# Decoder step on one core: the in-projection stage rearranged (A_V and A_G tiles alternate, convolution taps in pairs, a 24-row sample outer product, other places for norms and gates)

## The diff under test

- The tiles of A_V and A_G alternate in the weight stream, so a gated pair is complete after two tiles, and the width-31 convolution starts after tile 4 instead of tile 8. Its taps run on pairs of channel tiles (62 steps of two instructions), dealt out by a count for each tile from 4 to 34, instead of two taps on all four channel tiles behind each of the tiles 8 to 23.
- The sample group's outer product k v is made by matmuls over 24 rows of rounded parts (high, low, high against high, high, low), where it was a matmul in full float32 over 8 rows; `vd_v` gets two buffers in `mh`, and the diagonal form for the next head is made earlier.
- In `hooks`, reading a head's new state moves to a tile later than the VectorE work that makes it; the layernorm of A moves from tiles 25 to 31 to tiles 38 to 43.
- Four wide reciprocals on VectorE go: the head norm becomes Ln and Exp on ScalarE, and the recurrence's factor is made from the square of `a` on ScalarE. The bias of convolution C goes into its first tap, and tiles 36 to 39 are multiplied as they are taken.
- The out-projection consumes D, A, C, B in this order instead of A, D, C, B, and its wait ahead of the second four blocks asks for two low parts instead of three. The squares for the second rmsnorm move to ScalarE.

```diff
-OUT_ROWS = [0, 1, 2, 3, 12, 13, 14, 15, 8, 9, 10, 11, 4, 5, 6, 7]
+IN_TILES = [(g, m) for m in range(4) for g in (A_V, A_G)] + [(g, m) for g in IN_ORDER[2:] for m in range(4)]
+
+OUT_ROWS = [12, 13, 14, 15, 0, 1, 2, 3, 8, 9, 10, 11, 4, 5, 6, 7]
...
-        vd_v = flat(u)[0:B, 0:B * CH].rearrange("p (b v) -> p b v", b=B)
...
+        vd_v = [spare(mh, t, B * CH).rearrange("p (b v) -> p b v", b=B) for t in (8, 12)]
+        kv_parts = spare(ml, 8, 2 * HEADS * P).rearrange("p (c h d) -> p c h d", c=2, h=HEADS)
+        kv_rows = flat(cg)[:, 0:2 * HEADS * KV_ROWS].rearrange("p (c h r) -> p c h r", c=2, h=HEADS)
+        kv_hi = spare(ml, 12, 2 * HEADS * P).rearrange("p (c h d) -> p c h d", c=2, h=HEADS)
...
                 def h_kv8():
                     on("scored", l)
-                    act.activation(kv8[:, :, :, :], bank[0:B, 6:8, :].rearrange("p c (h d) -> p c h d", h=HEADS), ACT.Copy)\
-                        .then_inc(S["kv8_ready"].sem, 1)
+                    act.activation(kv_hi, bank[0:KV_ROWS, 6:8, :].rearrange("p c (h d) -> p c h d", h=HEADS), ACT.Copy)
+                    for c in range(2):
+                        i = act.activation(kv8[:, c, :, :], bank[0:KV_ROWS, 6 + c, :].rearrange("p (h d) -> p h d", h=HEADS),
+                                           ACT.Copy, scale=low_row[c])
+                    i.then_inc(S["kv8_ready"].sem, 1)
...
                 def h_ostd():
                     on("o_sums", l)
-                    i = act.activation(e[:, :, :], bank[:, 4:8, 0:T], ACT.Sqrt, scale=1.0 / CH, bias=eps_t)
-                    i.then_inc(S["o_std"].sem, 1)
+                    act.activation(e[:, :, :], bank[:, 4:8, 0:T], ACT.Ln, scale=1.0 / CH, bias=eps_t).then_inc(S["o_ln"].sem, 1)
+                    on("o_ln", l)
+                    act.activation(e[:, :, :], e[:, :, :], ACT.Exp, scale=-0.5).then_inc(S["o_rs"].sem, 1)
...
                     for m in range(4):
                         i = act.activation(e[:, m, :], q[:, m, :], ACT.Tanh, scale=sp[:, 6, m:m + 1])
                     i.then_inc(S["t_tanh"].sem, 1)
+                    on("t_tanh", l)
+                    on("a_exp", l)
+                    act.activation(q[:, :, :], ag[:, :, :], ACT.Square).then_inc(S["a_sq"].sem, 1)
...
+                    if kk % 4 == 3:
+                        n = kk // 4
+                        if n:
+                            on("x_added", l, n)
+                        else:
+                            on("mix_lo", l, 3)
+                        act.activation(e[:, :, :], x[:, kk - 3:kk + 1, :], ACT.Square).then_inc(S["x_sq"].sem, 1)
...
-                    for b0, src in ((6, k), (7, v)):
+                    for b0 in (6, 7):
                         for h in range(HEADS):
-                            i = pe.transpose(bank[0:B, b0, h * P:(h + 1) * P], src[:, h, SEQ:T], ident)
+                            i = pe.transpose(bank[0:KV_ROWS, b0, h * P:(h + 1) * P],
+                                             kv_rows[:, b0 - 6, h, :], ident)
...
-                        i = pe.matmul(bank[:, 4 + c, :], kv8[:, 0, h, :],
-                                      vd_v[:, 4 * c:4 * c + 4, :].rearrange("p b v -> p (b v)"), start=True, stop=True)
+                        i = pe.matmul(bank[:, 4 + c, :], kv_parts[:, 0, h, :],
+                                      vd_v[h % 2][:, 4 * c:4 * c + 4, :].rearrange("p b v -> p (b v)"), start=True, stop=True)
...
-                hooks = {20: [turn_kv], 21: [scores], 22: [chunk_states], 24: [outputs],
-                         25: [lambda: outer(0), column_sums(av, "conv_a", "ln_mean")],
-                         26: [lambda: read_state(0), lambda: outer(1)], 27: [lambda: read_state(1)],
-                         28: [column_sums(e, "ln_sq", "ln_var"), lambda: outer(2)],
-                         29: [lambda: read_state(2), lambda: outer(3)],
-                         31: [lambda: read_state(3)], 32: [head_sums],
-                         34: [gates(0, "o_std", "ga")], 35: [gates(1, "r_sig", "gx")]}
+                hooks = {20: [turn_kv], 21: [scores], 23: [chunk_states], 25: [outputs],
+                         27: [lambda: outer(0)], 28: [lambda: read_state(0), lambda: outer(1)], 29: [lambda: read_state(1)],
+                         30: [lambda: outer(2)], 31: [lambda: read_state(2), lambda: outer(3)], 32: [lambda: read_state(3)],
+                         34: [head_sums], 35: [gates(0, "o_ln", "ga")], 36: [gates(1, "r_sig", "gx")],
+                         38: [column_sums(av, "conv_a", "ln_mean")], 40: [column_sums(dg, "ln_sq", "ln_var")]}
...
                     if kk in (0, 4, 8):
-                        on("mix_lo", l, {0: 1, 4: 3, 8: 2}[kk])
+                        on("mix_lo", l, {0: 1, 4: 2, 8: 3}[kk])
...
-                def conv_a(n):
+                pairs = [0] * 12 + [0, 1] * 19 + [1] * 12
+                taps_done, undrained = [0, 0], set()
+
+                def conv_a(count):
+
                     def f():
-                        i = taps(av, u, lambda m, j: pw("wa", m, j), WA, range(2 * n, min(2 * n + 2, WA)))
-                        if n == 15:
-                            i.then_inc(S["conv_a"].sem, 1)
+                        for _ in range(min(count, 2 * WA - sum(taps_done))):
+                            pair = pairs[sum(taps_done)]
+                            n = taps_done[pair]
+                            if pair in undrained:
+                                dve.drain()
+                                undrained.clear()
+                            for m in (2 * pair, 2 * pair + 1):
+                                if n == 0:
+                                    dve.tensor_scalar(av[:, m, 0:SEQ], u[:, m, 0:SEQ], pw("wa", m, WA - 1), None, ALU.mult)
+                                else:
+                                    stt(av[:, m, n:SEQ], u[:, m, 0:SEQ - n], pw("wa", m, WA - 1 - n), av[:, m, n:SEQ],
+                                        ALU.mult, ALU.add)
+                            undrained.add(pair)
+                            taps_done[pair] += 1
+                        if sum(taps_done) == 2 * WA:
+                            dve.drain().then_inc(S["conv_a"].sem, 1)
...
                 def keys():
+                    for c, src in ((0, k), (1, v)):
+                        dve.tensor_copy(kv_rows[:, c, :, :].rearrange("p h (r b) -> p h r b", b=B),
+                                        src[:, :, SEQ:T].unsqueeze(2).broadcast_to([P, HEADS, 3, B]))
...
+                def kv_split():
+
+                    on("kv8_ready", l)
+                    for c in range(2):
+                        stt(kv_parts[:, c, :, :], kv_hi[:, c, :, :].bitcast(F32), high_row[c], kv8[:, c, :, :], ALU.mult, ALU.add)
+
                 def v_diag(h):
-                    if h:
-                        on("outer", l, h)
-                    else:
-                        on("kv8_ready", l)
-                    tt(vd_v, kv8[:, 1, h, :].unsqueeze(1).broadcast_to([B, B, CH]),
-                       batch_t.unsqueeze(2).broadcast_to([B, B, CH]), ALU.mult).then_inc(S["v_diag"].sem, 1)
+                    def f():
+                        if h > 1:
+                            on("outer", l, h - 1)
+                        elif h == 0:
+                            dve.drain()
+                        tt(vd_v[h % 2], kv_parts[:, 1, h, :].bitcast(F32).unsqueeze(1).broadcast_to([KV_ROWS, B, CH]),
+                           batch_t.unsqueeze(2).broadcast_to([KV_ROWS, B, CH]), ALU.mult).then_inc(S["v_diag"].sem, 1)
+                    return f
...
                 def s_new(h):
                     def f():
                         on("outer", l, h + 1)
-                        if h < HEADS - 1:
-                            v_diag(h + 1)
                         dve.wait_ge(s_loaded[h % 2], l * 32 + (h // 2) * 16 + 16)
...
                 def head_norm():
-                    on("o_std", l)
                     on("dg_silu", l)
                     tt(v[:, :, :], v[:, :, :], dg[:, :, :], ALU.mult)
-                    dve.reciprocal(e[:, 0:2, :], e[:, 0:2, :])
 
                 def head_norm_rest():
-                    dve.reciprocal(e[:, 2:4, :], e[:, 2:4, :])
+                    on("o_rs", l)
                     dve.drain()
                     tt(v[:, :, :], v[:, :, :], e[:, :, :], ALU.mult).then_inc(S["yd"].sem, 1)
...
                 def b_square():
 
                     on("t_tanh", l)
-                    dve.tensor_scalar(q[:, :, :], e[:, :, :], 1.0, None, ALU.add)
-                    dve.drain()
-                    dve.reciprocal(q[:, 0:2, :], q[:, 0:2, :])
-
-                def b_square_rest():
-                    dve.reciprocal(q[:, 2:4, :], q[:, 2:4, :])
-                    dve.drain()
-                    stt(q[:, :, :], e[:, :, :], 2.0, q[:, :, :], ALU.mult, ALU.mult)
+                    on("a_sq", l)
+                    stt(q[:, :, :], q[:, :, :], 1.0, e[:, :, :], ALU.add, ALU.mult)
```

(148 more changed lines are left out.)

4 lines of the change are left out of this document (2 added, 2 removed).

## The computation

```python
h = rmsnorm(x, g_mix)
a_v, a_g, b_b, b_c, b_x, c_g, c_x, d_q, d_k, d_v, d_g = split(h @ w_in, 11)          # 2048 -> 11 * 512
y_a = silu(layernorm(causal_dwconv(a_v * sigmoid(a_g), conv_a, w_conv_a)))           # width 31
y_b = b_b * causal_dwconv(b_c * b_x, conv_b, w_conv_b)                               # width 3
xr  = causal_dwconv(c_x, conv_c, w_conv_c) + b_conv_c                                # width 4
y_c = rglru(xr, r, i, lru_lambda, lru_h) * gelu(c_g)     # r, i: sigmoid of per-head matmuls of xr; a scan over time
q, k = rope(d_q), rope(d_k) * 128 ** -0.5
o, s = retention(q, k, d_v, ret_s)    # chunks of 128; per sample token and head: s = gamma * s + outer(k, v), o = q @ s
y_d = silu(d_g) * (o * rsqrt(mean(o * o) + EPS))
x = x + concat(y_a, y_b, y_c, y_d) @ w_out
h2 = rmsnorm(x, g_ffn)
x = x + (silu(causal_dwconv(h2 @ w_ffn_gate)) * (h2 @ w_ffn_up)) @ w_ffn_down
```

## The kernel as it stood

| | before |
|---|---|
| time, median of 3 (lowest, highest) | 2437.76 us (2436.48, 2439.02) |
| the profiled execution: time, span | 2436.67 us, 2434.9 us |
| TensorE matmul busy | 2342.9 us, 96% of the span, 18842 instructions |
| VectorE busy | 1663.8 us, 68%, 2612 instructions |
| ScalarE busy | 983.9 us, 40%, 1074 instructions |
| chain that ended last | TensorE 86%, VectorE 9%, VectorE's queue 3%, ScalarE 1% |
| mean granted TensorE clock | 0.979 of full speed |

### Its profile

The page is one execution under the profiler, slowest core; times in us unless marked ns, Lnnn a source line. Parts: engine busy times, 40 slices in busy tenths (PEclk is TensorE's granted clock), DMA queues, the critical chain, the costliest instruction groups (busy, mean ns, idle before and its releaser), DMA issues.

```text
span 2434.9 us, 44179 instructions
## 1 busy us (share of the span) xinstructions
PE 2342.9 (96%) x18842; PEld 2319.8 (95%) x18842; DVE 1663.8 (68%) x2612; ACT 983.9 (40%) x1074; POOL 0.2 (0%) x4
## 2 busy tenths in 40 slices
PE   7998989999999999999999899899999999999996
PEld 7987989999999999999999889899999999999996
DVE  7895676666666666666779937766666666666665
ACT  5332544444344334443453326344334433333442
POOL 0000000000000000000000000000000000000000
PEclk9998999999999999999999979999999999999998
DMA  7544446555555555555564434555555555555551
GB/s 262 180 156 138 150 136 205 179 189 169 189 182 180 184 184 183 181 171 189 178 204 162 164 121 157 168 182 181 184 185 181 173 181 188 182 178 190 182 182 72
DMA packets 118948, 426.06 MB, mean 175 GB/s; under 512 B 15456, under 2 KB 15712, under 8 KB 118752
## 3 DMA queue, kind: packets, MB, share of 16 engines
q1 hardware_dynamic: 111312, 405.80, 50.4%
q10 hardware_dynamic: 7440, 17.44, 2.0%
HBM read 413.71 MB, written 9.48 MB: 174 GB/s over the span
## 4 chain that ended last, share of the span: by engine, by line
PE 86%; DVE 9%; DVEq 3%; ACT 1%; issue 1%; DMA 0%; ACTq 0%
PE bank L501 28%; PE bank L502 28%; PE bank L503 27%; DVE av L738 3%; DVE wl L711 2%; DVEq L739 1%; PE bank L620 1%; DVEq L896 1%; PE bank L613 1%; PE bank L631 0%; PE bank L648 0%; DVE q L948 0%; DVE q L951 0%; ACT xh L231 0%; DVE x L1129 0%
## 5 line engine op out<-in xcount | busy, mean ns | idle before, releaser
L227 ACT ACTIVATE wh<-raw 128x1024 fp32r<-128x1024 f32 x768 | 812.9, 1062 | 1304.2 <-PE bank L503 1282.0
L501 PE MATMUL bank<-xh,wh 128*128 128x264 f32 x4224 | 1215.5, 288 | 39.2 <-DVE wl L711 39.2
L502 PE MATMUL bank<-xl,wh 128*128 128x264 f32 x4224 | 1207.3, 286 | 0.0
L503 PE MATMUL bank<-xh,wl 128*128 128x264 f32 x4224 | 1206.1, 286 | 0.0
L711 DVE TENSOR_TENSOR wl<-raw,wh 128x1024 fp32r<-128x1024 f32 x768 | 916.9, 1220 | 34.3 <-ACT wh L227 7.9
L501 PEld LDWEIGHTS bank<-xh,wh 128*128 128x128 f32 x4224 | 806.7, 191 | 48.7 <-DVE wl L711 29.6
L502 PEld LDWEIGHTS bank<-xl,wh 128*128 128x128 f32 x4224 | 807.0, 191 | 0.4
L503 PEld LDWEIGHTS bank<-xh,wl 128*128 128x128 f32 x4224 | 802.7, 190 | 0.0
L501 PE MATMUL bank<-mh,wh 128*128 128x264 f32 x1920 | 547.2, 285 | 8.6 <-DVE ml L1074 5.3
L502 PE MATMUL bank<-ml,wh 128*128 128x264 f32 x1920 | 547.0, 285 | 0.0
L503 PE MATMUL bank<-mh,wl 128*128 128x264 f32 x1920 | 544.4, 284 | 0.0
(11 more groups left out here) (183 smaller groups left out, 717.0 us busy)
## 6 DMA issues: line engine op xcount, KB each, us to landing
raw<-in_weights SPq DMA_DIRECT2D x768, 512.0 KB, 4.1
x<-in_x_in SPq DMA_DIRECT2D x4, 528.0 KB, 6.2
out_y<-x ACTq DMA_DIRECT2D x4, 528.0 KB, 2.7
s_own<-in_ret_state ACTq DMA_DIRECT2D x4, 512.0 KB, 5.8
k<-in_ret_state ACTq DMA_DIRECT2D x4, 512.0 KB, 4.5
out_new_ret_sample<-s_own ACTq DMA_DIRECT2D x4, 512.0 KB, 3.3
out_new_ret_sample<-k ACTq DMA_DIRECT2D x4, 512.0 KB, 4.6
dg<-in_ffn_state ACTq DMA_DIRECT2D x2, 528.0 KB, 3.7
```

Source lines behind the costliest of these rows:

```text
L227: act.activation(wh[:, i, :], raw[:, i, :], ACT.Copy).then_inc(hi_made, 1)
L501: pe.matmul(out, w_hi, rh, start=first, stop=False)
L502: pe.matmul(out, w_hi, rl, start=False, stop=False)
L503: return pe.matmul(out, w_lo, rh, start=False, stop=last)
```

## Forecast, written ahead of the run

TensorE was taken to bound the kernel. Gains of 11 + 10 + 9 + 5 = 35 us, less 3 for new waits, give 32 per layer; twice that is 64, plus about 4 in the first layer: 2370 us, range 2340 to 2400.

## On the chip

Run time went down by 2.8%.

The changed kernel takes 2369.47 us (median of four, 2368.62 to 2369.92) against 2438.08 us before (median of four), a ratio of 0.9717 with a 95% interval of 0.9705 to 0.9729. That is 68.6 us less, a mean of 34.3 us in each layer. The two layers gain nearly alike: ScalarE issues the first load for the second layer at these times (start us, us, engine, line, operation), before and after, so the first layer is 32.3 us shorter and all behind it 35.0 us.

A forecast was written before the change was run, and what follows sets the result against it.

The forecast's parts named there:

- Spreading the taps and dropping reciprocals takes away 11 of 14.1 us of waits for low parts: Second layer, convolution taps on full VectorE: TensorE's 14.1 us of waits for low parts shrink by about 11 us.
- Reading the state one tile later removes 10.3 us of stops: Second layer, new sample state: TensorE's two stops, 10.3 us together, all go when it is read one tile later.
- 9 us of low clock come back, since the stops lead into it: Around the sample-state stops, clock at 0.74 and 0.67 for 40 us: 9 us expected back in the layer.
- Four outer products give about 5 us: Sample group's outer product, four heads: 1.91 us each becomes an estimated 0.5 us, about 5 us gained.
- 3 us for new waits at the entry of the out-projection: Out-projection entry: 3 us taken off the gain, since A's layernorm ends just ahead, on the VectorE that runs the scan.
- About 4 us more in the first layer: First layer: its longer stretch was to give about 4 us beyond the gain of each layer.
- The other side: Out-projection entry: A's chain meets the scan, some 35 us more per layer, clock halved, about 2445 us; slower given 0.05.

## Looking back

### Why the prediction was right, and which of its terms were off

The prediction was 2370 us by a sum of 32 us in each layer and about 4 more in the first; measured were 2369.5 us, a mean of 34.3 us in each layer. The main cause is that three kinds of lost TensorE time went, each priced by undoing it alone in the changed kernel: the stops for the sample state with the low clock behind them (27.7 us in both layers), the waits while the convolution's taps run, most of them for the low parts of the weights (20.8 us), and the float32 outer product (14.3 us). Undone together they bring 64.9 of the 68.6 us back, to 2434.4 us.

The traces of these kernels say where the time goes. The table gives, in us, what each profiled execution has above that of the changed kernel: its span, the waits of TensorE, and the price of the low clock (busy us of TensorE times the share of the clock that is missing, summed over stretches of 0.5 us; 14.9 us in the changed kernel).

| kernel | span | waits | low clock |
|---|---|---|---|
| before the change | 67.3 | 31.6 | 22.5 |
| changed, state updates back beside their reads | 28.7 | 16.3 | 12.6 |
| changed, taps bunched behind tiles 8 to 23 | 16.9 | 14.1 | -0.3 |
| changed, float32 outer product | 14.0 | 0.2 | 3.8 |
| changed, all three undone | 65.5 | 30.7 | 23.0 |

The longer float32 outer product adds 10 us of its own in the first row and the last two: 8 outer products of 1.91 us in place of 0.66. So of the 67.3 us some 32 were waits, some 22 the low clock and 10 the outer product, and about 3 are not accounted for.

- **Spreading the taps and dropping reciprocals takes away 11 of 14.1 us of waits for low parts.** In the second layer's trace 12.4 of the 14.1 us went, but the row was read wrongly as the taps' alone. It summed a whole layer, and only 4.6 us of it lay in the taps, beside 2.0 us of other waits there that the sum left out; 7.8 us were waited in the last chunks of the in-projection and 1.7 us behind its end. What the spreading itself removed is 14.1 us of waits in both layers, 10.5 of them for low parts; without it the kernel took 20.8 us longer, and what makes up the other 6.7 us stays open.
- **Reading the state one tile later removes 10.3 us of stops.** Right: the trace has none left. With the updates moved back beside the reads there were four stops of 4.0 us; the 1.1 us missing from 5.1 went with the diagonal form for the next head, 1.21 us on VectorE, which the change no longer makes ahead of the update.
- **9 us of low clock come back, since the stops lead into it.** Right in kind, too large in size. With the stops put back the kernel lost 27.7 us, of which 16.1 us were the stops and 11.6 us the clock, 5.8 us in each layer. The failing step was to give all of the low clock in that stretch to the stops. Some of it has no stop ahead: in the changed kernel the clock still reads 0.76 and 0.82 for 8 us behind a read followed by an outer product.
- **Four outer products give about 5 us.** Too small: 14.3 us in both layers, 7 in each. The matmuls' length was about right (0.66 us measured, 0.5 estimated, from 1.91), and some 4 us of low clock in the two layers come with the longer ones.
- **3 us for new waits at the entry of the out-projection.** Too small: a stop of 8.2 us in each layer has come there, for the low part of A, and it takes back what went just ahead of it (the 7.8 us in the last chunks of the in-projection). More than half of it is the scan that VectorE runs ahead of A's low part: with the scan moved behind that low part the stop fell from 8.2 to 3.0 us in the second layer, and the kernel to 2358.9 us, 10.6 us less. Whether the layernorm of A, which now ends there, makes the rest was not tried.
- **About 4 us more in the first layer.** No row was given for it, and it did not come: the first layer is 32.3 us shorter, and all behind it 35.0 us.
- **The other side**, a stop at the entry some 35 us longer in each layer, did not come: the waits around the entry, 9.5 us before, are 9.9 us now.

The four reciprocals less, the squares on ScalarE, the later layernorm and the other order of the out-projection show little together: 3.3 us were left with the other three parts undone. They were not priced one by one, so a gain and a loss among them may cancel.

So the total was hit more closely than its terms, and that it came within 1 us is luck. In each layer the stops' clock was put 3 us too high, the outer product 2 us too low and the new stop 5 us too low, and the sum left out both the other waits in the taps and the part of the low clock that has other causes.

### What to carry to other kernels

A wait summed over a stage says how much, not where: split it by stretch before pricing a change against it, since the same releaser may stand at two places, and a change in one leaves the other alone. Moving work on a second engine out of a full stretch paid here (20.8 us over both layers), while less of that work in all did not do so by itself: with the other three parts undone VectorE was busy for 1623.5 us in place of 1663.8, and the kernel was 3.3 us faster. A consumer placed directly behind the tile after which its producer starts cost a full stop of 4.0 us and then the clock; one tile of distance removed the stop and more than half of the low clock behind it. And a wait that has gone can come back under another name close by: look at what the same stretch waits for after the change.

### What the runs showed of the hardware

- With the state updates put back beside their reads, a stop of 4.0 us was followed by some 9 us at 0.50 of the granted clock, that is 1.2 in place of 2.4 GHz, though TensorE counts as busy from its first matmul on; so four such stops cost 16.1 us themselves and 11.6 us behind. The Trainium skill, in "TensorE: Matmul & The Clock Gate", part 1, section "What's actually happening", says of this that "the default state is throttled, and activity releases the throttle"; the trace agrees, with 0.50 at the restart after each of the four stops.
- The clock fell without any idle time too, which I had not expected. In the changed kernel 16 matmuls of one column and two of 512 columns over 24 rows, 2.34 us in which TensorE counts as busy, were followed by about 3.5 us at 0.50 (0.76 and 0.82 over two stretches of 4 us). The 16 small ones alone, one tile later, were not (1.00). Nor did it fall there each time: with the taps bunched the same two groups of matmuls at 1380.6 us left it at 1.00, and those at 1403.1 us were followed by 0.74 and 0.84 over two stretches of 4 us. So in these traces a TensorE that counts as busy throughout was not always granted the full clock, and why it fell in one place and not in the other stays open.
